# Prompt attention: query remainders on 128 partitions, softplus remainder on DVE for two of four pairs

## The diff under test

The query remainder tile gets 128 partitions, with the remainder on both halves, and its product with the keys uses all 128 rows. For pairs 2 and 3 the softplus remainder is made by DVE, with a semaphore of its own. The next pair's halves are prepared at steps 6 and 13 in place of 14 and 18. The gate, the next pair's keys, queries and values are loaded ahead of the third page group.

```diff
--- before.py
+++ after.py
@@ -499,7 +499,7 @@
 PROD_AT = (0, 3, 5, 8, 10, 12, 15, 17)
 VALUES_AT = (3, 5, 7, 9, 11, 13, 15, 17)
 CLIP_AT, MASK_AT, COLUMNS_AT, SUFFIX_AT, SUMS_AT = 19, 19, 20, 21, 22
-PREP_AT = (14, 18)
+PREP_AT = (6, 13)
 VALUES_IN_AT = (13, 17)
 GATE_0_AT, GATE_1_AT = 10, 2
 
@@ -528,6 +528,7 @@
     NJ = NP // G
     W = NP * SBH
     SUF = 10
+    POOL_STEPS = NS * (S - NW - 1)
     pt, bias_all, qbc, pa, osT, raw, vt = keep.pt, keep.bias_all, keep.qbc, keep.a, keep.osT, keep.kq_raw, keep.vt
 
     def step(t):
@@ -562,7 +563,7 @@
 
         ks = sb("k_stack", [128, 2, 2, T], f32r)
         qh = sb("q_hi", [128, 2, 2, T], f32r)
-        ql = sb("q_lo", [64, 2, 2, T], f32r)
+        ql = sb("q_lo", [128, 2, 2, T], f32r)
         gate, gated = sb("gate", [128, T]), sb("gated", [128, T])
         kp, vp = sb("k_pages", [128, 2, G * 512]), sb("v_pages", [128, 2, G * 512])
         prod = sb("prod", [128, G * 512])
@@ -584,12 +585,17 @@
             sem(x) for x in ("z", "zc", "e", "l", "sp", "sp_hi", "sp_lo"))
         acc_done, sum_done, a_done, av_done, og_done, stored, zeroed = (
             sem(x) for x in ("acc", "sum", "a", "av", "og", "stored", "zeroed"))
+        lo_done_dve = sem("sp_lo_dve")
         kp_in, vp_in = ([sem(f"{n}{u}") for u in range(2)] for n in ("k_pages_in", "v_pages_in"))
         (prod_done, red_done, zb_done, pzc_done, pe_done, pl_done, psp_done, suf_done, psum_done, t_done, pa_done,
          pv_done, om_done, col_done, os_done, s_gate_in, s_gated_done, s_stored) = (
             sem(x) for x in ("pg_prod", "pg_red", "pg_zb", "pg_zc", "pg_e", "pg_l", "pg_sp", "pg_suf", "pg_sum", "pg_t",
                              "pg_a", "pg_pv", "pg_om", "pg_col", "pg_os", "s_gate_in", "s_gated", "s_stored"))
         block = ctx.enter_context(nc.Block())
+
+        def lo(t):
+
+            return (lo_done, t + 1) if t < POOL_STEPS else (lo_done_dve, t - POOL_STEPS + 1)
 
         @block.sync
         def _(sp):
@@ -622,19 +628,19 @@
 
             for p in range(PAIRS):
                 for j in range(NJ):
+                    if j == 2:
+                        if p:
+                            store(p - 1)
+                        sp.dma_start(gate[:, :], ab[AB_Z + p][:, 0:T]).then_inc(gate_in, 16)
+                        if p + 1 < PAIRS:
+                            for u in range(2):
+                                load_head(p + 1, u)
+                            sp.wait_ge(vt_done, 2 * p + 2)
+                            sp.dma_start(vt[:, 0:T], ab[AB_V + 1 + p][:, 0:T]).then_inc(v_in, 16)
                     if p + NW + 1 < S:
                         k_pages(p, j)
                     if p + NW < S:
                         v_pages(p, j)
-                    if j == 1 and p + 1 < PAIRS:
-                        sp.wait_ge(vt_done, 2 * p + 2)
-                        sp.dma_start(vt[:, 0:T], ab[AB_V + 1 + p][:, 0:T]).then_inc(v_in, 16)
-                    if j == 2:
-                        if p:
-                            store(p - 1)
-                        sp.dma_start(gate[:, :], ab[AB_Z + p][:, 0:T]).then_inc(gate_in, 16)
-                    if j in (3, 4) and p + 1 < PAIRS:
-                        load_head(p + 1, j - 3)
             sp.dma_start(s_gate[:, :, :], ab[AB_Z:AB_Z + 4, :, T:NT].rearrange("t p n -> p t n")).then_inc(s_gate_in, 16)
             sp.wait_ge(s_gated_done, 1)
             sp.dma_start(og[0:4, :, T:NT].rearrange("t p n -> p t n"), s_gated[:, :, :]).then_inc(s_stored, 16)
@@ -662,7 +668,7 @@
                     pe.wait_ge(a_done, t - NZ + 1)
                 o, cols, keys = ps[:, ZB + t % NZ, n0:512], slice(512 * c + n0, 512 * c + 512), slice(128 * i, 128 * i + 128)
                 pe.matmul(o, ks[:, p % 2, u, keys], qh[:, p % 2, u, cols], start=True, stop=False)
-                last = pe.matmul(o, ks[0:64, p % 2, u, keys], ql[:, p % 2, u, cols], start=False, stop=(i < 4 * c))
+                last = pe.matmul(o, ks[:, p % 2, u, keys], ql[:, p % 2, u, cols], start=False, stop=(i < 4 * c))
                 if i >= 4 * c:
                     last = pe.matmul(ps[:, ZB + t % NZ, n0:n0 + 128], ident_r[:, :], mask_r[:, :], start=False, stop=True)
                 last.then_inc(z_done, 1)
@@ -670,7 +676,7 @@
             def sums(t):
                 n0 = n0_of(t)
                 o = ps[:, ZB + t % NZ, n0:512]
-                pe.wait_ge(lo_done, t + 1)
+                pe.wait_ge(*lo(t))
                 pe.matmul(o, tri_r[:, :], sp_hi[:, t % 3, n0:512], start=False, stop=False, skip_group_check=True)
                 last = pe.matmul(o, tri_r[:, :], sp_lo[:, t % 3, n0:512], start=False, stop=top(t), skip_group_check=True)
                 if not top(t):
@@ -756,8 +762,8 @@
                 dve.tensor_tensor(ks[64:128, p % 2, u, :], raw[64:128, u, 0, :], ks[64:128, p % 2, u, :].bitcast(f32),
                                   ALU.subtract).then_inc(prepared[u], 1)
                 dve.wait_ge(qh_done[u], p + 1)
-                dve.scalar_tensor_tensor(ql[:, p % 2, u, :], raw[0:64, u, 1, :], SBD ** -0.5,
-                                         qh[0:64, p % 2, u, :].bitcast(f32), ALU.mult, ALU.subtract).then_inc(prepared[u], 1)
+                dve.scalar_tensor_tensor(ql[:, p % 2, u, :], raw[:, u, 1, :], SBD ** -0.5,
+                                         qh[:, p % 2, u, :].bitcast(f32), ALU.mult, ALU.subtract).then_inc(prepared[u], 1)
 
             def clip(t):
                 n0 = n0_of(t)
@@ -772,9 +778,15 @@
                 dve.wait_ge(l_done, t + 1)
                 if t >= 3:
                     dve.wait_ge(acc_done, accs(t - 2))
-                    dve.wait_ge(lo_done, t - 2)
+                    dve.wait_ge(*lo(t - 3))
                 dve.scalar_tensor_tensor(sp_[:, t % 3, n0:512], ps[:, ZB + t % NZ, n0:512], bias(t),
                                          zc[:, t % 3, n0:512], ALU.add, ALU.max).then_inc(sp_done, 1)
+
+            def low(t):
+                n0 = n0_of(t)
+                dve.wait_ge(hi_done, t + 1)
+                dve.tensor_tensor(sp_lo[:, t % 3, n0:512], sp_[:, t % 3, n0:512], sp_hi[:, t % 3, n0:512].bitcast(f32),
+                                  ALU.subtract).then_inc(lo_done_dve, 1)
 
             def gated_out(p, c):
                 dve.wait_ge(av_done, NS * p + (NS if c else 8))
@@ -852,6 +864,8 @@
                         softplus(t + 1)
                     if t + 3 < NT_:
                         clip(t + 3)
+                    if POOL_STEPS <= t + 1 < NT_:
+                        low(t + 1)
                     if s in PROD_AT and scores_too:
                         product(p, PROD_AT.index(s))
                     if s - 1 in PROD_AT and scores_too:
@@ -988,7 +1002,7 @@
             for t in range(NT_):
                 if not last_block(t):
                     later(t)
-                if t + 1 < NT_:
+                if t + 1 < POOL_STEPS:
                     low(t + 1)
```

## The program it belongs to

```python
def stick_breaking_block(q, k, v, bias, q_pos, k_pos):
    z = (jnp.einsum('bqhd,bkhd->bhqk', q, k).astype(jnp.float32) * (SB_HEAD_DIM ** -0.5)
         + bias.astype(jnp.float32)[None, :, None, None])
    mask = k_pos[None, :] < q_pos[:, None]
    log_keep = jnp.where(mask, jax.nn.log_sigmoid(-z), 0.0)
    between = lax.cumsum(log_keep, axis=3, reverse=True) - log_keep
    a = jnp.where(mask, jnp.exp(jax.nn.log_sigmoid(z) + between), 0.0)
    return jnp.einsum('bhqk,bkhd->bqhd', a.astype(v.dtype), v)
```

## Where the time went without the edit

| what | value |
|---|---|
| time, median of 3 executions | 3349.52 us (3347.48 to 3351.84) |
| the profiled execution's own time | 3350.71 us |
| its span | 3349.0 us |
| TensorE matmul busy | 2927.3 us, 87% |
| DVE busy | 1527.5 us, 46% |
| ScalarE busy | 864.6 us, 26% |
| pool engine busy | 584.1 us, 17% |

### One profiled run, no edit

The page is one execution under the profiler, slowest core; times in us unless marked ns, Lnnn a source line. Parts: engine busy times, 40 slices in busy tenths (PEclk is TensorE's granted clock), DMA queues, the critical chain, the costliest instruction groups (busy, mean ns, idle before and its releaser), DMA issues. The chain is left out here.

```text
span 3349.0 us, 46167 instructions
## 1 busy us (share of the span) xinstructions
PE 2927.3 (87%) x17599; PEld 2559.3 (76%) x17599; DVE 1527.5 (46%) x1933; ACT 864.6 (26%) x1330; POOL 584.1 (17%) x536
## 2 busy tenths in 40 slices
PE   8999998888976888788888999999888898888887
PEld 7988887333436787788568999999777788888657
DVE  6277867775465673341434221111355652241423
ACT  5211112555752101220322000011232232220231
POOL 0002221545621221100010120000222301100011
PEclk9999999778988998899999999999888899989988
DMA  7379997865035002313641322222454453213641
GB/s 263 120 252 330 364 325 250 251 197 151 26 137 165 19 19 80 120 38 117 218 150 50 113 95 101 94 82 101 172 179 160 138 182 104 95 38 113 218 154 63
DMA packets 240146, 489.51 MB, mean 146 GB/s; under 512 B 37897, under 2 KB 98954, under 8 KB 239634
## 3 DMA queue, kind: packets, MB, share of 16 engines
q1 hardware_dynamic: 220690, 420.65, 37.1%
q0 software_dynamic: 15120, 51.46, 4.4%
q10 hardware_dynamic: 4176, 15.32, 1.2%
HBM read 378.83 MB, written 112.78 MB: 147 GB/s over the span
## 5 line engine op out<-in xcount | busy, mean ns | idle before, releaser
L414 PE MATMUL ps<-in_hi,w_hi 128*128 128x344 f32 x2496 | 806.4, 323 | 92.9 <-DVE in_lo L317 92.9
L415 PE MATMUL ps<-in_lo,w_hi 128*128 128x344 f32 x2496 | 803.3, 322 | 0.0
L416 PE MATMUL ps<-in_hi,w_lo 128*128 128x344 f32 x2496 | 802.8, 322 | 0.0
L414 PEld LDWEIGHTS ps<-in_hi,w_hi 128*128 128x128 f32 x2496 | 474.4, 190 | 96.7 <-DVE in_lo L317 96.7
L415 PEld LDWEIGHTS ps<-in_lo,w_hi 128*128 128x128 f32 x2496 | 474.6, 190 | 0.0
L416 PEld LDWEIGHTS ps<-in_hi,w_lo 128*128 128x128 f32 x2496 | 474.3, 190 | 0.0
L273 DVE CAST w_hi<-w_raw 128x1024 fp32r<-128x1024 f32 x64 | 47.5, 742 | 512.0 <-PE ps L416 498.7
L277 POOL TENSOR_TENSOR w_lo<-w_raw,w_hi 128x1024 fp32r<-128x1024 f32 x40 | 95.3, 2388 | 1025.1 <-ACT w_hi L273 1025.1
L1523 PE MATMUL ps<-in_hi,wv_hi 128*128 128x344 f32 x696 | 227.8, 327 | 2.2 <-DVE wv_lo L1371 2.2
L1525 PE MATMUL ps<-in_hi,wv_lo 128*128 128x344 f32 x696 | 222.9, 320 | 0.0
L1524 PE MATMUL ps<-in_lo,wv_hi 128*128 128x344 f32 x696 | 222.9, 320 | 0.0
(11 more groups left out here) (351 smaller groups left out, 5293.5 us busy)
## 6 DMA issues: line engine op xcount, KB each, us to landing
k_pages<-in_cache_k SPq DMA_DIRECT2D x256, 256.0 KB, 4.5
v_pages<-in_cache_v POOLq DMA_DIRECT2D x160, 256.0 KB, 5.3
cc<-stage SPq DMA_DIRECT2D x48, 516.0 KB, 2.7
v_pages<-in_cache_v SPq DMA_DIRECT2D x96, 256.0 KB, 3.0
w_raw<-in_w_c SPq DMA_DIRECT2D x48, 512.0 KB, 4.2
in_raw<-og SPq DMA_DIRECT2D x40, 516.0 KB, 5.6
kq_raw<-in_w_mem SPq DMA_DIRECT2D x32, 512.0 KB, 4.0
xs_kv<-in_mem_k SPq DMA_DIRECT2D x16, 1024.0 KB, 7.1
```

What stands on the lines that cost most here:

```text
L414: pe.matmul(o, w_hi[:, u, a:b], h, start=(kt == 0), stop=False)
L415: pe.matmul(o, w_hi[:, u, a:b], l, start=False, stop=False)
L416: return pe.matmul(o, w_lo[:, u, a:b], h, start=False, stop=(kt == KT - 1))
```

## Forecast, written ahead of the run

TensorE was taken to bound the attention stage's last part, its first part being shared with page loads. Gains of 10, 4 and 2 us less 3 us lost make 13 us net: 3336 us, range 3316 to 3352.

## On the chip

Faster: a run takes 0.76% less time than it did.

The changed kernel takes 3325.11 us (3323.66 to 3325.97) beside 3350.68 us (3347.48 to 3355.78) for the kernel before on the same chip: a ratio of 0.9924, with a 95% interval of 0.9908 to 0.9940, so about 25.5 us less.

A forecast was written before the change was run, and what follows sets the result against it.

The forecast's parts named there:

- the wider query remainder: At the 64-row product in the attention stage: both weight loads would overlap; 17 us likelier, about 10 us left after waits.
- the softplus remainder on DVE: Half of the steps' remainders go from the pool engine (1.12 us) to DVE (some 0.75 us): about 4 us returned.
- earlier preparation: At the pair boundary: preparing the next pair earlier unclogs DVE; 2 us gained.
- loads ahead of the pages: Head and value loads precede the third page group, where TensorE already waits 20.6 us for value pages: 3 us lost.
- the last pair to be bound by TensorE: Attention stage, window in its last pair: TensorE busy 77.42 of 85 us at clock 0.98, almost no DMA, so it bounds.
- The way to end slower: In-order DVE: remainders wait for ScalarE's high half, holding back softplus; 14 us, without load gains 3364 us; slower: chance 0.08.

## Looking back

### Why the prediction was near, and which of its terms were not

The forecast was 3336 us in a range of 3316 to 3352, a gain of 13 us, made up of 10 us from the wider query remainder, 4 us from the softplus remainder on DVE, 2 us from earlier preparation, less 3 us for loads ahead of the pages. The kernel took 3325.11 us, 25.5 us less than the 3350.68 us beside it, so about twice the gain. Two parts of the change make it, about half each: the query remainder at full height (alone 10.7 us less), and the loads and preparations moved together (alone 9.4 us less). The third, the softplus remainder on DVE, gives nothing. The two halves alone come to 20.1 us; the intervals do not tell whether the 5 us that are left come from their working together or are noise.

- **The wider query remainder: mechanism right, its sum right partly by luck, place wrong.** The prediction said that the weight loads at both ends of the 64-row product are not hidden, and that 128 rows hide them. With the 128 rows alone the kernel took 0.9968 of the time before (0.9954 to 0.9982), 10.7 us less, where 10 were forecast. In the trace of the changed kernel the 0.24 us idle in front of the load for that product is gone, and the load goes out 0.11 us after the matmul ahead of it starts. The Trainium skill, in "TensorEngine Tiling (Array Packing)", section Key Properties, says that a change of tiling mode drains TensorE. The trace agrees, with 0.24 and 0.25 us of idle before the loads at the two changes of height and none before these two loads once both heights are equal. But the prediction set a saving of 0.18 us a step, 17 us in all, with 7 us of it lost in waits. In a full-size step the time from the first product to the sum fell by 0.28 us (0.85 to 0.57), and TensorE's busy time in the attention stage fell by 41.2 us with this part alone; that more of it was lost in waits, too, brought the sum out near. In the first pair of heads TensorE's 10 us less of busy time became 9.8 us more of waiting, for softplus remainders and value pages. And the prediction took the last pair to be bound by TensorE. That pair gained 2.4 us of the 9.5 that the stage lost, pair 2 gained 5.7. In the last pair TensorE was busy 5.0 us less, and its wait for the softplus remainder grew from 3.3 to 5.6 us. ScalarE was busy there 44.5 of 54.3 us before and 44.6 of 51.9 after; that its chain is the bound is not shown.
- **Loads and preparations: the term that was wrong, in sign too.** The prediction priced them apart, 2 us gained and 3 lost, so 1 us lost. Together, with nothing else changed, they gave a ratio of 0.9972 (0.9960 to 0.9984), 9.4 us less. Alone, each came out in keeping with its price: the preparations moved alone gave 0.9994 (0.9980 to 1.0009), about 2 us less and not clear of nothing, and the loads moved alone gave 1.0022 (1.0008 to 1.0037), about 7 us more. What failed was adding them: some 15 us of gain lie in the coupling. The early loads put a wait for the third group of cached pages into steps 7 and 8 of the 24 steps of a pair: in the changed kernel DVE waited 10.10 and 9.82 us for key pages in the first two pairs, and TensorE 9.55 us for value pages in the third. Without them, the early preparation makes ScalarE and DVE wait for the next pair's keys and queries, 39.8 us in three pairs. With both, the keys and queries are there by the time the wait for pages ends, and only that wait is paid: steps 7 and 8 of three pairs take 45.7 us with both moved, 45.5 with the loads alone, 56.9 with the preparations alone and 17.7 before. In return, pages are waited for 3 times in these pairs (23.2 us) with the loads moved, in place of 13 times (33.5 us), none of them behind the third group; steps 12 to 17 take 80.9 us for 103.3 before. The preparations no longer stand in steps 14 and 18, which takes steps 12 to 17 on from 80.9 to 71.5 us, and steps 20 and 21 from 36.0 to 21.2 us.
- **The softplus remainder on DVE: a term of 4 us that measured nothing.** The forecast took half of the steps and a shorter operation for time: 0.75 us by its estimate for 512 columns, against 1.12 us on the pool engine, which is the mean over all widths. At 512 columns the operation took 0.99 us on DVE on average, and 1.27 us on the pool engine in the same two pairs before. Alone this part gave 1.0002 (0.9989 to 1.0015), and the change without it 0.9920 (0.9897 to 0.9943), like the change with it, 0.9924. Pairs 2 and 3 take 126.2 us either way. Of the 26.5 us that TensorE waited for this remainder before, only 8.6 lay in the two pairs that were moved; beside the other two parts it waited there 9.4 us with the pool engine and 7.9 us with DVE. The remainder waits for the high half, a cast on ScalarE, on whichever engine makes it: 87.6 of 88.1 us of the idle time before these subtractions in the changed kernel, 80.3 on the pool engine and 7.3 on DVE, ended with that cast. The pool engine, relieved of half its busy time in these pairs (86.0 to 40.3 us), was not what limited them.
- **The way to end slower did not come about.** It had DVE's fixed order cost 0.3 us on each of 48 steps; the part alone changed the time by no more than 0.15% (5 us) either way.

The waits and the times of steps are read from single traces; the end-to-end ratios bear out the sign of the coupling and its size of some 15 us, give or take 8 by an estimate from their intervals. Which of the loads moved (gate, keys and queries, values) the coupling needs was not separated. Why pair 2 gains more from the wider query remainder (5.7 us) than pair 3 (2.4 us), though it has the same number of steps, was not taken apart further.

### What to carry to other kernels

Do not add up the prices of a transfer moved earlier and of the work that consumes it moved earlier: test the four combinations, since each alone may cost a stall that both together pay only once. A product of half the height between full-height products is worth a look at the weight loads at both of its ends: here filling the other rows took 0.28 us off a full-size step, though of 41.2 us less busy time on TensorE only about 10 us appeared, as waits for pages and for other engines took up the rest. Before an engine's long operation is shortened, look at what releases it and at how much is waited for it in the very stretch that is changed: here 8.6 us of 26.5.

### What the runs showed of the hardware

A matmul of 64 rows between matmuls of 128 rows had its weight load begin 0.42 us after the matmul ahead of it, with 0.24 us of idle before the load; with 128 rows throughout the load began after 0.11 us, while the matmul ahead of it ran. After a long wait the products ran slower: the sum over the softplus's high half that followed a wait of 9.58 us in the changed kernel took 0.80 us, for 0.50 us of the same shape behind a wait of 0.68 us in the last pair. The granted clock bears this out: it was 1.00 from 608.0 to 610.4 us, where TensorE was busy before the long wait, and 0.50 from 619.9 to 622.0 us, behind it, the upper and the lower of the two levels (2.4 and 1.2 GHz). Over a stretch with waits it is a mix of the two: 0.78 in each of the first two pairs of the kernel before, and 1.00 over the last.
